# A convolution's table of taps: made by 24 picking matmuls on the chip, in place of a loaded table

### What is the reference?

```python
def reference(x, c, w_ada, b_ada, w_in, ...):          # x (4, 8192, 1024), c (4, 1024)
    shift, scale, gate = jnp.split(jax.nn.silu(c) @ w_ada + b_ada, 3, axis=-1)
    h = layer_norm(x) * (1.0 + scale[:, None, :]) + shift[:, None, :]
    proj = h @ w_in + b_in                             # w_in (1024, 2560): u_a | z_a | glu_b | z_b
    pooled = causal_multiscale_pool(u_a)
    y_a = (group-wise pooled @ w_pool + b_pool) * ls_pool * jax.nn.silu(z_a)
    v = glu_b[..., :512] * jax.nn.sigmoid(glu_b[..., 512:])
    v = causal_depthwise_conv(v, w_dw, b_dw)           # 31 taps for each of 512 channels
    v = jax.nn.silu(layer_norm(v) * ln_conv_g + ln_conv_b)
    y_b = (v @ w_pw + b_pw) * jax.nn.silu(z_b)
    y = jnp.concatenate([y_a, y_b], axis=-1) @ w_out + b_out
    return layer_norm(alpha * x + gate[:, None, :] * y) * ln_post_g + ln_post_b
```

### What was edited?

The host passes the 16 x 992 taps (63 KB) in place of the 128 x 1280 table (655 KB). SyncE loads them first of all, into a corner of `gpbt` that isn't yet in use. VectorE writes them as bf16 between zeros (`tabp`) and puts a 16 x 16 identity into a row of zeros (`pick`). Three banks of TensorE then take eight matmuls each, one for each phase, with a window of `pick` on one side and a shifted view of `tabp` on the other; ScalarE copies the banks to `wtabt`, between its two Silus and its first square root. The three banks come first in the rotation of the eight, so the later users of every bank move on by three.

```diff
@@ -62,7 +62,7 @@
 
 def pf_groups():
 
-    order = [("tph", 0, 0)] + [("tp", 0, q) for q in range(4)] + [("mod", 0, 0)]
+    order = [("tab", 0, i) for i in range(3)] + [("tph", 0, 0)] + [("tp", 0, q) for q in range(4)] + [("mod", 0, 0)]
     for k in range(NT):
         b = k - 1
         order += [("sig", k, j) for j in range(4)]
...
@@ -125,6 +125,8 @@
         return "cvo", 4 * k + i + 1
     if kind == "st":
         return "var", k + 1
+    if kind == "tab":
+        return "tabo", i + 1
     if kind == "mod":
         return "modcol", 1
     if kind == "tph":
...
@@ -269,6 +271,13 @@
         gate = gpbt[:, 0:D]
         boutst = gpbt[:, D:2 * D]
 
+        NPAD = NPH - 1 + ND * NPH
+        tabs = gpbt[0:NC16, 0:32 * KW].rearrange("p (g l) -> p g l", l=KW)
+        tabp = gpbt[0:NC16, D:D + 16 * NPAD].bitcast(BF16).rearrange("p (g l) -> p g l", l=NPAD)
+        tabg = (0, 12, 24, 32)
+
+        pick = tmph[:].rearrange("p a b -> p (a b)").bitcast(BF16)[0:NC16, 0:2 * 128 - NC16]
+
         def xcount(n):
             return 16 * (n // 3 + 1)
 
...
@@ -334,6 +343,7 @@
                 e.dma_start_transpose(out=hT[k % 2][:, :, s * 128:(s + 1) * 128],
                                       in_=xn[:, s, :]).then_inc(S["d_tr"], 16)
 
+            e.dma_start(out=gpbt[0:NC16, 0:32 * KW], in_=wtab[:, :]).then_inc(S["d_wtab"], 16)
             e.dma_start(out=colt[:], in_=cols[:, :]).then_inc(S["d_cols"], 16)
             for n in range(5):
                 load_x(n)
...
@@ -515,6 +525,17 @@
                                        start=(kc == 0), stop=(kc == 7))
                     ins.then_inc(S["gmod"], 1)
 
+            e.wait_ge(S["tabz"], 4)
+            for i in range(3):
+                g0, g1 = tabg[i], tabg[i + 1]
+                bk = take("tab", 0, i)
+                for p in range(NPH):
+                    ins = e.matmul(bk[:, 0:(g1 - g0) * ND * NPH].rearrange("p (g l) -> p g l", l=ND * NPH),
+                                   lhsT=pick[:, 128 - NC16 - NC16 * p:256 - NC16 - NC16 * p],
+                                   rhs=tabp[:, g0:g1, NPH - 1 - p:NPAD - p],
+                                   start=(p == 0), stop=(p == NPH - 1))
+                ins.then_inc(S["tab"], 1)
+
             e.wait_ge(S["init"], 1)
             e.wait_ge(S["xn"], 1)
             bk = take("tph", 0, 0)[:].bitcast(BF16)
...
@@ -532,7 +553,8 @@
 
             e.wait_ge(S["siluc"], 2)
             e.wait_ge(S["init"], 5)
-            e.matmul(bank("mod", 0, 0)[:, 0:16], lhsT=ident[:], rhs=zcol[:], start=True, stop=False)
+            bk = take("mod", 0, 0)
+            e.matmul(bk[:, 0:16], lhsT=ident[:], rhs=zcol[:], start=True, stop=False)
             for kc in range(6):
                 mod_rows(kc)
             for q in range(4):
...
@@ -540,9 +562,10 @@
             mod_rows(6)
             mod_rows(7).then_inc(S["mod"], 1)
 
+            bk = take("sig", 0, 0)
             wide = onesbf[:].unsqueeze(1).broadcast_to([128, 4, 128])
             for n in range(28):
-                e.matmul(bank("sig", 0, 0)[:].rearrange("p (a b) -> p a b", b=128), lhsT=ident[:], rhs=wide,
+                e.matmul(bk[:].rearrange("p (a b) -> p a b", b=128), lhsT=ident[:], rhs=wide,
                          start=True, stop=True)
 
             for j in range(4):
...
@@ -736,6 +759,11 @@
             e.wait_ge(S["d_cols"], 16)
             e.activation(out=siluc[:], in_=col(C_C, 8), func=AF.Silu).then_inc(S["siluc"], 1)
             e.activation(out=siluc16[:], in_=col(C_C, 8), func=AF.Silu).then_inc(S["siluc"], 1)
+            for i in range(3):
+                w = (tabg[i + 1] - tabg[i]) * ND * NPH
+                e.wait_ge(S["tab"], i + 1)
+                e.activation(out=wtabt[:, tabg[i] * ND * NPH:tabg[i] * ND * NPH + w], in_=bank("tab", 0, i)[:, 0:w],
+                             func=AF.Identity).then_inc(S["tabo"], 1)
             e.wait_ge(S["init"], 4)
             std_x(0)
             norm_x(0)
...
@@ -1052,7 +1080,13 @@
                 e.wait_ge(S["f_ve"], root[n])
                 e.reciprocal(out=frs[r][:], in_=fve[r][:]).then_inc(S["f_rs"], 1)
 
+            e.memset(pick, 0.0).then_inc(S["tabz"], 1)
+            e.memset(tabp, 0.0).then_inc(S["tabz"], 1)
+            e.wait_ge(S["d_wtab"], 16)
+            e.wait_ge(S["tabz"], 2)
+            e.tensor_copy(out=tabp[:, :, NPH - 1:NPH - 1 + KW], in_=tabs).then_inc(S["tabz"], 1)
             e.wait_ge(S["identf"], 4)
+            e.tensor_copy(out=pick[:, 128 - NC16:128], in_=identf[0:NC16, 0:NC16]).then_inc(S["tabz"], 1)
             e.tensor_copy(out=ident[:], in_=identf).then_inc(S["init"], 1)
             e.memset(epst[:], EPS).then_inc(S["init"], 1)
             e.memset(onesbf[:], 1.0).then_inc(S["init"], 1)
...
@@ -1065,7 +1099,7 @@
             def conv_weights(i):
                 if i == 0:
                     e.wait_ge(S["repi"], 1)
-                    e.wait_ge(S["d_wtab"], 16)
+                    e.wait_ge(S["tabo"], 3)
                 e.tensor_tensor(
                     out=wconv[:, 4 * i:4 * i + 4].rearrange("p g d (q c) -> p (g d q) c", c=NC16),
                     in0=wtabt[:, 160 * i:160 * (i + 1)].unsqueeze(2).broadcast_to([128, 160, NC16]),
...
@@ -1306,8 +1340,6 @@
 
             for kc in range(8):
                 e.dma_start(out=wa[kc], in_=w_ada[kc * 128:(kc + 1) * 128, 0:2048]).then_inc(S["d_wa%d" % kc], 16)
-                if kc == 0:
-                    e.dma_start(out=wtabt, in_=wtab[:, :]).then_inc(S["d_wtab"], 16)
                 if kc == 1:
                     e.memset(identf, 0.0).then_inc(S["identf"], 1)
                     e.memset(blkf, 1.0 / 512.0).then_inc(S["identf"], 1)
...
@@ -1445,10 +1477,6 @@
     bd = np.asarray(inp["b_dw"], f32).reshape(4, NC16, 8).transpose(1, 2, 0).reshape(NC16, 32)
     cols[:, C_BDW:C_BDW + 32] = np.tile(bd, (NPH, 1))
     wd = np.asarray(inp["w_dw"], f32)[:, 0, :].reshape(KW, 4, NC16, 8).transpose(2, 3, 1, 0).reshape(NC16, 32, KW)
-    wtab = np.zeros((NPH, NC16, 32, ND * NPH), dtype=f32)
-    for p in range(NPH):
-        for lag in range(KW):
-            wtab[p, :, :, lag + p] = wd[:, :, KW - 1 - lag]
     rows = np.stack([b_ada[2048:3072], np.asarray(inp["b_out"], f32)])
     gpb = np.concatenate([np.broadcast_to(np.asarray(inp["ln_post_g"], f32)[None, :], (128, D)),
                           np.broadcast_to(np.asarray(inp["ln_post_b"], f32)[None, :], (128, D))], axis=1)
...
@@ -1456,7 +1484,7 @@
         "x": np.ascontiguousarray(xe),
         "cols": cols,
         "rows": np.ascontiguousarray(rows),
-        "wtab": np.ascontiguousarray(wtab.reshape(128, 32 * ND * NPH)),
+        "wtab": np.ascontiguousarray(wd[:, :, ::-1].reshape(NC16, 32 * KW)),
         "gpb": np.ascontiguousarray(gpb),
         "w_ada": np.ascontiguousarray(np.asarray(inp["w_ada"], f32)),
         "w_in": np.ascontiguousarray(np.asarray(inp["w_in"], f32)),
```

More of the change, by code:

```diff
@@ L48 @@
     "d_tr", "d_v8", "d_cn",
-    "trh", "tr", "mod", "gmod", "iph", "ip", "cv", "st", "pw", "gl", "op",
-    "siluc", "l_ve", "xn", "hth", "htr", "ht", "uh", "u", "za", "sigh", "sig", "zb",
+    "tab", "trh", "tr", "mod", "gmod", "iph", "ip", "cv", "st", "pw", "gl", "op",
+    "tabo", "siluc", "l_ve", "xn", "hth", "htr", "ht", "uh", "u", "za", "sigh", "sig", "zb",
     "csq", "sqt", "std", "lnv", "f_ve", "f_mr", "f_nmr", "fin",
-    "init", "repi", "wconv", "bmask", "modcol", "rep", "gate", "bprow", "fold", "htm", "l_mv", "l_nm",
+    "init", "tabz", "repi", "wconv", "bmask", "modcol", "rep", "gate", "bprow", "fold", "htm", "l_mv", "l_nm",
     "ahv", "pooled", "cvo", "var", "rstd", "cnorm", "vh", "v", "yb", "ya", "opb", "opev", "f_mv", "f_rs", "f_nm", "f_t", "affd",
@@ L145, in build_nc @@
     rows = din("rows", [2, 1024])
-    wtab = din("wtab", [128, 32 * ND * NPH])
+    wtab = din("wtab", [NC16, 32 * KW])
     gpb = din("gpb", [128, 2 * D])
```

### What did one profiled run look like?

The page is one execution under the profiler, slowest core; times in us unless marked ns, Lnnn a source line. Parts: engine busy times, 40 slices in busy tenths (PEclk is TensorE's granted clock), DMA queues, the critical chain, the costliest instruction groups (busy, mean ns, idle before and its releaser), DMA issues.

```text
span 559.9 us, 12803 instructions; the slowest of 8 cores (553.2 to 559.9 us)
## 1 busy us (share of the span) xinstructions
PE 504.5 (90%) x4097; PEld 264.0 (47%) x4097; DVE 391.2 (70%) x605; ACT 296.2 (53%) x404; POOL 333.6 (60%) x354
## 2 busy tenths in 40 slices
PE   0149998998999999999999999999999999999991
PEld 0134465446444465446544654464545554465440
DVE  2669546765999756985688567867587755759774
ACT  2343157744656338663856565744873395225641
POOL 7000056615725876786668665875588548739677
PEclk9999998998999999999999999999999999999996
DMA  8999999399932677359633953299127904590313
GB/s 148 195 182 158 183 243 233 67 175 171 266 71 106 162 169 209 76 153 170 209 76 108 220 204 52 102 209 245 25 90 198 184 2 114 113 303 2 115 76 150
DMA packets 68192, 83.03 MB, mean 148 GB/s; under 512 B 29952, under 2 KB 52096, under 8 KB 68000
## 3 DMA queue, kind: packets, MB, share of 16 engines
q1 hardware_dynamic: 52464, 63.80, 43.6%
q0 software_dynamic: 9904, 15.66, 18.2%
q10 hardware_dynamic: 5760, 2.76, 2.6%
HBM read 65.09 MB, written 16.78 MB: 146 GB/s over the span
## 4 chain that ended last, share of the span: by engine, by line
PE 59%; DMA 8%; another core or an unknown queue 7%; ACT 6%; issue 5%; POOL 5%; SPq 4%; DVE 3%; ACTq 1%; POOLq 1%; DVEq 0%
PE pF L429 33%; PE pF L500 15%; PE pF L451 5%; PE pF L474 3%; DMA hT<-xn 3%; DMA ubuf<-wtab 2%; SPq L334 2%; DMA xin<-x 2%; POOL xin L1297 1%; PE pF L463 1%; PE pF L460 1%; ACT xn L627 1%; DMA v<-vsrc 1%; POOL fball L1297 1%
## 5 line engine op out<-in xcount | busy, mean ns | idle before, releaser
L429 PE MATMUL pF<-hT,win 128*128 128x512 bf16 x1280 | 282.2, 379 | 2.7 <-ACT hT L647 2.7
L429 PEld LDWEIGHTS pF<-hT,win 128*128 128x128 bf16 x1280 | 124.4, 98 | 151.5 <-issue 4.7
L500 PE MATMUL pF<-wout,arena 128*128 128x512 bf16 x448 | 99.4, 379 | 0.4 <-ACT arena L682 0.4
L1297 POOL TENSOR_TENSOR fball<-fball,gpbt 128x1024 f32<-128x1024 f32 x28 | 68.5, 2447 | 31.3 <-ACT fball L701 31.3
L1299 POOL TENSOR_TENSOR fball<-fball,gpbt 128x1024 f32<-128x1024 f32 x28 | 67.8, 2422 | 4.0
L500 PEld LDWEIGHTS pF<-wout,arena 128*128 128x128 bf16 x448 | 43.3, 98 | 52.1 <-issue 1.2
L1270 POOL TENSOR_TENSOR scr<-ubuf 128x527 f32<-128x527 f32 x32 | 35.0, 1093 | 47.5 <-DVE arena L951 41.4
L627 ACT ACTIVATE xn<-xin,lstat 128x1024 bf16<-128x1024 f32 x32 | 38.7, 1242 | 31.6 <-POOL lstat L1249 25.8
L1245 POOL TENSOR_SCALAR lstat<-lstat 128x1 f32<-128x1 f32 x28 | 6.2, 223 | 82.1 <-DVE lstat L892 80.6
L951 DVE SCALAR_TENSOR_TENSOR arena<-scr,ubuf 128x512 bf16<-128x512 f32 x32 | 24.2, 757 | 41.6 <-POOL scr L1270 25.7
L911 DVE SCALAR_TENSOR_TENSOR vsrc<-pF,colt,arena 128x512 bf16<-128x512 f32 x32 | 36.6, 1152 | 18.1 <-PE pF L429 17.8
(11 more groups left out here) (135 smaller groups left out, 665.6 us busy)
## 6 DMA issues: line engine op xcount, KB each, us to landing
xin<-x SPq DMA_DIRECT2D x35, 512.0 KB, 8.5
fball<-x SPq DMA_DIRECT2D x28, 512.0 KB, 5.9
y<-fball SPq DMA_DIRECT2D x28, 512.0 KB, 3.2
win<-w_in POOLq DMA_DIRECT2D x5, 1024.0 KB, 51.3
arena<-arena SPq DMA_DIRECT2D x56, 64.0 KB, 2.5
v<-vsrc ACTq DMA_DIRECT2D x32, 68.0 KB, 3.8
v<-vsrc SPq DMA_DIRECT2D x32, 68.0 KB, 4.1
wout<-w_ada POOLq DMA_DIRECT2D x4, 512.0 KB, 16.5
```

The lines of the kernel that those rows point to most:

```text
L429: ins = e.matmul(bk[:], lhsT=win[:, kc, m * 128:(m + 1) * 128], rhs=hT[k % 2][:, kc, :], start=(kc == 0), stop=(kc == 7))
L500: ins = e.matmul(bk[:], lhsT=lhs, rhs=wout[:, kc, h * 512:(h + 1) * 512], start=(kc == 0), stop=(kc == 7 and not bias_by_matmul(b, i)))
L1297: chain(e.tensor_tensor(out=fb(n), in0=fb(n), in1=gpbt[:, 0:D], op=ALU.mult))
```

### How long did it take before?

| | us |
|---|---|
| median of the runs | 561.21 |
| time of the profiled execution | 561.41 |
| its span (slowest core; the eight: 553.2 to 559.9) | 559.9 |
| TensorE matmul busy | 504.5 (90%) |
| VectorE busy | 391.2 (70%) |
| GpSimd busy | 333.6 (60%) |
| ScalarE busy | 296.2 (53%) |

### What was expected?

TensorE was taken as busy nearly all the time from the input projection at about 48 us, DMA as the limit before. Gains of 0 to 1 us at the start and 1 to 2 behind, about 1.7 of 561.2, gave 559.5 us (556.5 to 562.5).

### Did it help?

New time over old: 1.0035, so close to no change.

With the change the kernel takes 563.58 us (median of 20 runs), against 562.19 us for the kernel before (20 runs): a ratio of 1.0035, with a 95% interval of 1.0021 to 1.0049. It is slower by a third of a per cent. The medians are over all runs; the ratio leaves out three of them, two before and one after, that took 617 to 649 us, the last with the cores of one die at a lower clock. The profiled execution took 563.6 us, with a span of 562.0 us on its slowest core, core 0 (eight cores: 555.4 to 562.0).

The account below looks back on a forecast made before the run.

Parts of the forecast that it names:

- the start: Before the input projection: it starts within 1 us of 48 us, giving a gain of 0 to 1 us.
- the earlier weights: Weight queue: without 320 KB of table, later weights land about 2.5 us earlier, giving 1 to 2 us behind the start.
- TensorE's 24 matmuls, 7 to 8 us, table at 13 to 14 us: Before the projection: picking matmuls start near 5.5 us, take 7 to 8 us; table ready at 13 to 14, against 15.2.
- a way to about 563 us: Slower case at the start: all 24 matmuls at 0.4 us, table at 15.5 us, row 4 loaded 2 us later.
- First normalization at about 15 us, first product as before or earlier: ScalarE's first normalization moves from 13.8 to about 15 us; the first product starts about as before or half a microsecond earlier.
- the forecast 47 to 49: Start of TensorE's input projection: expected within 1 us of 48 us.
- `w_in` 2.5 us earlier, 1 to 2 us gained behind the start: Earlier w_in releases the second tile's input rows, cutting part of TensorE's 2.4 us wait near 89 us and smaller waits.

### Why was the prediction wrong?

The prediction was 559.5 us, a gain of 1.7 us, with a range of 556.5 to 562.5. Measured were 563.58 us against 562.19, a ratio of 1.0035 (1.0021 to 1.0049).

**The main cause** is a term that the sum didn't have: where TensorE's longer program is cut. The prediction added up the start and the earlier weights, and gave the 53 more instructions no price beyond their own time. The engine's instructions come by DMA in packets of 16 KB while the kernel runs, and the traces' unexplained stops stand whole multiples of 256 instructions apart. The 24 picking matmuls, their weight loads and five waits make the program 53 instructions longer, so every later piece ends 53 instructions earlier in the work. One end now falls three matmuls behind the convolution of the fourth tile, in which 160 matmuls and 160 weight loads go by in 4.9 us. TensorE stood there on all eight cores, 0.6 to 3.0 us from one matmul's start to the next in place of 0.2, on core 0 until 1.5 us after the packet had come. It stood in other places too, near 88 us above all and on some cores near 317. Up to the fourth tile these stops make 3.1 us on the mean core, but cost nothing that the traces show: TensorE's idle time there, all causes together, is 6.8 us against 7.8 before, as other waits shrank in return. Shown both ways: the kernel before with 26 useless one-column matmuls (52 instructions) took 1.0062 of its time (1.0034 to 1.0090) and had the same gap on all eight cores; the changed kernel with 102 such matmuls, which bring the growth to 257 instructions, one whole piece and one more, had it on none and took 0.9954 (0.9938 to 0.9970). From the fourth tile's convolution to the sixth's the mean core needs 118.5 us before, 120.9 us with the change, 120.9 us with the 26, 118.6 us with the 102. In the Trainium skill, "Advanced Engine Details and Errata", section "ISA Cache", a line of the instruction cache is 16 KB or 256 instructions; the packets here agree, at 0.57 MB in 35. Why this end hurts and others don't can be read from the trace: with the convolution in it, the piece ahead of the stop ran in 4.1 us on core 0, and the packet started only 3.6 us after the piece had, and was there 1.2 us later. In the kernel before, the piece up to the same count of instructions holds other work and took 8.3 us (core 7), and none that took 10 us or more ended in a stop. What makes a packet start sooner or later is open.

**TensorE's 24 matmuls, 7 to 8 us, table at 13 to 14 us.** They took 8.69 us, and the table was ready at 14.5 us. The prediction had named a way to about 563 us: all 24 at the slow rate, ScalarE's first root behind them, and the load of row 4 2 us later. The matmuls did run at the slow rate, and the load of row 4 was issued 2.0 us later (at 23.3 and not 21.4 us on core 0), so the time it gave came nearly true. But that is luck: the changed kernel with 102 small matmuls more has as late a start, the load of row 4 at 23.4 us and the projection at 49.1, and is faster than the kernel before (0.9954).

**First normalization at about 15 us, first product as before or earlier.** This step missed. ScalarE's first normalization starts at 16.8 us. The first product of `wconv` starts at 16.7 us on core 0, and 1.8 us later than before on the mean of the cores (15.03 to 16.85). The sum left out the 1.28 us in which ScalarE loads its table for the root behind the three copies. It also left out that SyncE's new load moves the row loads 0.45 us back, behind the second slice of `w_ada`, which GpSimd issues at 2.3 us: VectorE could begin on row tile 1 at 14.0 to 15.1 us, not 10.9 to 12.2. Three runs part the two reasons. With 3 picking matmuls in place of 24, and small ones for the rest, the start was as late (first normalization 16.7 us, projection 48.9); with 3 picking matmuls and the taps' load issued by ScalarE the projection started at 46.8 us; with all 24, 102 small matmuls more and the taps' load by ScalarE at 49.1 us. So each reason is enough alone. The projection's start moved by 1.1 us on the mean of the cores (47.6 to 48.7), inside the forecast 47 to 49.

**`w_in` 2.5 us earlier, 1 to 2 us gained behind the start.** Both were seen, the link between them wasn't. On the mean of the cores the first four groups landed 1.5 to 1.9 us earlier and the last 5.2. The changed kernel turns 1.1 us behind at the projection into 1.1 us ahead at the fourth tile, 2.2 us. Leaving out the table load alone, with zeros in the table's place, gave 0.9967 (0.9942 to 0.9991), a gain of 1.9 us; but in its profiled execution the last group landed 1.6 us later than before, the stretch from the projection to the fourth tile took 204.6 us against 203.6, and the end was no earlier (557.0 and 556.8 us). The changed kernel differs from the one before in more than the load: all later users of TensorE's banks move on by three, and no run moved them alone. So whether the gain comes from the missing load stays open.

With 102 small matmuls more, so that the pieces end where they did, the change is worth 1.7 to 2.6 us (0.9969 with the taps' load by ScalarE, 0.9954 without). That is close to the forecast 1.7 us, but it doesn't bear out the forecast's reason for it. The size of the main cause stays open too: the traces of the changed kernel with and without the 102 matmuls differ by 1.8 us at the end of the mean core and by 2.4 us between the slowest cores, and the timed ratios by 0.8%, or 4.5 us. The widths of the two intervals allow 2.9 to 6.2 us.

### What carries over to other kernels?

A busy TensorE can wait for its own instructions: look for gaps that the profile puts down to "issue" and that stand at the same instruction on every core, and for the instruction queue's packet just ahead of them. When a change adds or removes TensorE instructions, compare the time with that of a version padded by small matmuls in idle time up to a whole number of 16 KB pieces, before the change's own work is blamed or praised. And a small load put first in a queue isn't free: behind the 0.45 us of its issue VectorE could begin on row tile 1 3 us later (14.6 and not 11.6 us on the mean of the cores); with the load issued by ScalarE it was 12.2. That a large weight load got ahead in between is the likely reason.

### What did the runs show of the hardware?

- TensorE's stops for instructions stand whole multiples of 256 instructions apart (55 stops in the traces of eight kernels), and on cores with a whole record work went on 1.2 to 1.9 us after the end of the instruction packet.
- 52 instructions without use, run while TensorE was idle anyway, made a 560 us kernel slower by 0.62%; 204 more made the changed one faster by 0.8%.
- The picking matmuls ran 0.40 us apart at 480 columns and 0.27 us apart at 320, which is 1.2 columns in a nanosecond from 5.3 to 14 us: the lower of the two clock levels, 1.2 GHz, on an engine that had done nothing before. The granted clock of the same stretch reads 1.00, in the column behind POOL:

```profile
5.00:14.00 9.00, 8.69 (x24) 3.27 (x24) 2.33 (x11) 1.96 (x5) 7.59 (x11) 1.00 1.03 182
```

  By the Trainium skill, "TensorE: Matmul & The Clock Gate", section "Wait — 56ns, not 53.3ns?", matmuls start N ÷ 1.2 GHz apart while the array is cold; for 480 columns that makes 0.40 us, and the trace agrees.
- The 102 one-column matmuls took 2.88 us, 28 ns each, weight loads included.
